# Differential attention: the eight narrowing key tiles of each diagonal laid out as five full-width steps

## The edit

The diagonal of a group becomes five steps of full width. Its 20 blocks (key tile, query block) are laid into the four 128-column positions of the five steps, so a head has 68 steps and each of them has one exponential of 2 x 512 columns and eight products. Steps 0, 2 and 3 of a diagonal hold the masked blocks; step 2 holds two of them, so its mask instruction covers two blocks. The last step holds only blocks of u = 3. A step of several key tiles has one score matmul for each of them. The 20 projection blocks, before four steps each, take four steps for K and three for V and Q, cut as 4+3+1, 3+3+2 and 4+4 units; their place in the head is shifted. The waits for K and V now stand at fixed steps of a group. The first gathers of a group's results wait for one step later than before, relative to the group's end, and the final scaling comes 7 steps after the group's end, not 9.

```diff
@@ -565,9 +565,15 @@
     t_ab = sig('t_ab')
     t_at = sig('t_at')
     BLK = ['k0', 'v0', 'q0', 'k1', 'v1', 'q1', 'k2', 'v2', 'k3', 'v3', 'q2', 'k4', 'v4', 'k5', 'v5', 'q3', 'k6', 'v6', 'k7', 'v7']
-    MEND = (8, 24, 48, 80)
-    FIRST = 54
+    MEND = (5, 18, 39, 68)
+    HS = 68
+    NS = 8 * HS
     UPF = 7
+    BSTART = []
+    for name in BLK:
+        BSTART.append(BSTART[-1] + blen if BSTART else -24)
+        blen = 4 if name[0] == 'k' else 3
+    PIECES = {'k': ((0, 4, 0), (4, 7, 0), (7, 8, 1)), 'v': ((0, 3, 0), (3, 6, 0), (6, 8, 1)), 'q': ((0, 4, 0), (4, 8, 0))}
 
     def kv(h, b):
         return 32 * h + sum(1 if x[0] == 'v' else 2 for x in BLK[:b + 1])
@@ -575,33 +581,58 @@
     def kvn(h, name):
         return kv(h, BLK.index(name))
 
-    def blk_at(g):
-        u = g - FIRST + 80
-        return u // 80, u % 80 // 4, u % 4
+    def piece_at(g):
+        for h in (g // HS, g // HS + 1):
+            for b, name in enumerate(BLK):
+                r = g - HS * h - BSTART[b]
+                if 0 <= r < len(PIECES[name[0]]) and h < 8 and (h or b >= UPF):
+                    return (h, b) + PIECES[name[0]][r]
+        return None
 
     def tile_of(T):
-        n = T % 80
-        m = 0 if n < 8 else 1 if n < 24 else 2 if n < 48 else 3
-        return T // 80, m, n - 4 * m * (m + 1)
+        n = T % HS
+        m = 0 if n < MEND[0] else 1 if n < MEND[1] else 2 if n < MEND[2] else 3
+        return T // HS, m, n - (MEND[m] - 8 * m - 5)
+
+    def diag_parts(m, d):
+
+        e = 8 * m
+        return (((e, 0, 4, 0),),
+                ((e + 1, 0, 4, 0),),
+                ((e + 2, 1, 4, 1), (e + 4, 2, 3, 0)),
+                ((e + 3, 1, 3, 1), (e + 5, 2, 3, 0), (e + 6, 3, 4, 3)),
+                ((e + 3, 3, 4, 0), (e + 4, 3, 4, 1), (e + 5, 3, 4, 2), (e + 7, 3, 4, 3)))[d]
+
+    def parts_of(T):
+
+        h, m, n = tile_of(T)
+        return ((n, 0, 4, 0),) if n < 8 * m else diag_parts(m, n - 8 * m)
+
+    def blocks_of(T):
+        return [(i, u, pos + u - u0) for i, u0, u1, pos in parts_of(T) for u in range(u0, u1)]
+
+    def is_masked(m, i, u):
+        return i == 8 * m + 2 * u
 
     def last_of(hm):
-        return 80 * (hm // 4) + MEND[hm % 4] - 1
+        return HS * (hm // 4) + MEND[hm % 4] - 1
 
     def closing_at(g, d):
         for m in range(4):
-            if (g - d) % 80 == MEND[m] - 1 and 0 <= g - d < 640:
-                return 4 * ((g - d) // 80) + m
+            if (g - d) % HS == MEND[m] - 1 and 0 <= g - d < NS:
+                return 4 * ((g - d) // HS) + m
         return None
 
-    def col0(m, i):
-        return (i - 8 * m) // 2 * 128 if i >= 8 * m else 0
-
     def masked(T):
-        h, m, i = tile_of(T)
-        return i >= 8 * m and i % 2 == 0
+        h, m, n = tile_of(T)
+        return n - 8 * m in (0, 2, 3)
 
     def masks_to(T):
         return sum(1 for t in range(T) if masked(t))
+
+    def uses_end(c):
+
+        return 68 if c >= 6 else 39 + 4 * c + 4
 
     def oreg(a, u):
         if u < 3:
@@ -695,16 +726,16 @@
             e.wait_ge(m_og.h, 48)
         if kind == 'v':
             if h:
-                e.wait_ge(t_av.h, 80 * (h - 1) + 52 + 4 * c)
+                e.wait_ge(t_av.h, HS * (h - 1) + uses_end(c))
             t_kv.on(e.tensor_copy(out=Vg[:, 4 * c:4 * c + 4, 0:128], in_=bk.rearrange("p (j d) -> p j d", j=4)))
         elif kind == 'k':
             if h:
-                e.wait_ge(t_s.h, 80 * (h - 1) + 52 + 4 * c)
+                e.wait_ge(t_s.h, HS * (h - 1) + uses_end(c))
             t_kv.on(e.tensor_copy(out=KTa[0:64, c * 512:(c + 1) * 512], in_=bk[0:64, :]))
             t_kv.on(e.tensor_copy(out=KTb[64:128, c * 512:(c + 1) * 512], in_=bk[64:128, :]))
         else:
             if h:
-                e.wait_ge(t_s.h, 80 * (h - 1) + MEND[c])
+                e.wait_ge(t_s.h, HS * (h - 1) + MEND[c])
             t_kv.on(e.tensor_copy(out=QTa[0:64, c * 512:(c + 1) * 512], in_=bk[0:64, :]))
...
@@ -1009,11 +1040,15 @@
 
     def attn_pool(e):
         def mask(T):
-            h, m, i = tile_of(T)
-            c0 = col0(m, i)
-            blk = Pb[T % 3][:, :, c0:c0 + 128]
+            h, m, n = tile_of(T)
+            at = [pos for i, u, pos in blocks_of(T) if is_masked(m, i, u)]
+            blk = Pb[T % 3][:, :, 128 * min(at):128 * max(at) + 128]
+            pattern = [[0, 2], [1, 128]]
+            if len(at) == 2:
+                blk = blk.rearrange("p a (b t) -> p a b t", b=2)
+                pattern = [[0, 2], [0, 2], [1, 128]]
             e.wait_ge(t_e.h, T + 1)
-            t_cm.on(e.affine_select(out=blk, in_=blk, pattern=[[0, 2], [1, 128]], compare_op=ALU.is_ge, fill=0.0, base=0,
+            t_cm.on(e.affine_select(out=blk, in_=blk, pattern=pattern, compare_op=ALU.is_ge, fill=0.0, base=0,
                                     channel_multiplier=-1))
...
@@ -1034,53 +1069,56 @@
 
     def attn_pe(e):
         def scores(T):
-            h, m, i = tile_of(T)
-            c0 = col0(m, i)
-            if i == 0:
+            h, m, n = tile_of(T)
+            if n == 0:
                 e.wait_ge(t_kv.h, kvn(h, 'q%d' % m))
                 e.wait_ge(qaug_ld[m].h, 32 * (h + 1))
-            if i % 4 == 0 and i // 8 == m:
-                e.wait_ge(t_kv.h, kvn(h, 'k%d' % (i // 4)))
+                e.wait_ge(t_kv.h, kvn(h, 'k%d' % (2 * m)))
+            if n == 8 * m + 2:
+                e.wait_ge(t_kv.h, kvn(h, 'k%d' % (2 * m + 1)))
             if T >= 2:
                 e.wait_ge(t_e.h, T - 1)
             for a in range(2):
                 KTx, QTx = (KTb, QTb) if a else (KTa, QTa)
                 bk = bank(2 * (T % 2) + a)
-                ins = e.matmul(bk[:, c0:512], lhsT=KTx[:, i * 128:(i + 1) * 128], rhs=QTx[:, m * 512 + c0:(m + 1) * 512],
-                               start=True, stop=True)
+                for i, u0, u1, pos in parts_of(T):
+                    ins = e.matmul(bk[:, 128 * pos:128 * (pos + u1 - u0)], lhsT=KTx[:, i * 128:(i + 1) * 128],
+                                   rhs=QTx[:, m * 512 + 128 * u0:m * 512 + 128 * u1], start=True, stop=True)
             t_s.on(ins)
 
+        def product(T, i, u, pos, first, last):
+            for a in range(2):
+                ins = e.matmul(oreg(a, u), lhsT=Pb[T % 3][:, a, pos * 128:(pos + 1) * 128], rhs=Vg[:, i, 0:129],
+                               start=first and (u < 3 or a == 0), stop=last, skip_group_check=True)
+            return ins
+
         def products(T):
-            h, m, i = tile_of(T)
-            c0 = col0(m, i)
+            h, m, n = tile_of(T)
             hm = 4 * h + m
-            if i % 4 == 0 and i // 8 == m:
-                e.wait_ge(t_kv.h, kvn(h, 'v%d' % (i // 4)))
+            if n == 8 * m:
+                e.wait_ge(t_kv.h, kvn(h, 'v%d' % (2 * m)))
+            if n == 8 * m + 2:
+                e.wait_ge(t_kv.h, kvn(h, 'v%d' % (2 * m + 1)))
             if T == 0:
                 e.wait_ge(t_kv.h, kv(0, UPF - 1))
                 e.wait_ge(t_one.h, 1)
-            if i == 0 and hm:
+            if n == 0 and hm:
                 e.wait_ge(t_oc.h, 3 * hm - 1)
             e.wait_ge(t_e.h, T + 1)
-            dg = masked(T)
-            u0 = c0 // 128 + (1 if dg else 0)
-            for u in range(u0, 4):
-                for a in range(2):
-                    if i == 0 and hm and u == 3 and a == 0:
-                        e.wait_ge(t_oc.h, 3 * hm)
-                    ins = e.matmul(oreg(a, u), lhsT=Pb[T % 3][:, a, u * 128:(u + 1) * 128], rhs=Vg[:, i, 0:129],
-                                   start=(i == 0 and (u == u0 or (u == 3 and a == 0))), stop=(i == 8 * m + 2 * u + 1),
-                                   skip_group_check=True)
-            if not dg:
+            todo = [x for x in blocks_of(T) if not is_masked(m, x[0], x[1])]
+            for k, (i, u, pos) in enumerate(todo):
+                if n == 0 and hm and u == 3:
+                    e.wait_ge(t_oc.h, 3 * hm)
+                ins = product(T, i, u, pos, n == 0 and (k == 0 or u == 3), i == 8 * m + (1, 3, 3, 7)[u])
+            if not masked(T):
                 t_av.on(ins)
 
         def diagonal(T):
-            h, m, i = tile_of(T)
-            u = col0(m, i) // 128
+            h, m, n = tile_of(T)
             e.wait_ge(t_cm.h, masks_to(T) + 1)
-            for a in range(2):
-                ins = e.matmul(oreg(a, u), lhsT=Pb[T % 3][:, a, u * 128:(u + 1) * 128], rhs=Vg[:, i, 0:129],
-                               start=False, stop=False, skip_group_check=True)
+            for i, u, pos in blocks_of(T):
+                if is_masked(m, i, u):
+                    ins = product(T, i, u, pos, False, False)
             t_av.on(ins)
 
         e.wait_ge(kaug_ld.h, 64)
@@ -1089,17 +1127,17 @@
         e.wait_ge(m_oe.h, 64)
         e.wait_ge(m_t.h, 64)
         scores(1)
-        for T in range(640):
-            if T + 2 < 640:
+        for T in range(NS):
+            if T + 2 < NS:
                 scores(T + 2)
             if T and masked(T - 1):
 ```

(47 more changed lines are left out.)

## The program it belongs to

```python
def one_block(args):                       # q_blocks of 128 queries
    qb, start = args
    qpos = start + jnp.arange(Q_BLOCK)
    dist = qpos[:, None] - key_pos[None, :]
    causal = dist >= 0
    bias = -slopes[:, None, None] * dist.astype(f32)
    s = jnp.einsum('bhmqd,bhmkd->bhmqk', qb, k) + bias[None, :, None]
    s = jnp.where(causal, s, -jnp.inf)
    p = jax.nn.softmax(s, axis=-1)
    a = p[:, :, 0] - lam_full * p[:, :, 1]
    return jnp.einsum('bhqk,bhkd->bhqd', a, vf)
```

## Where the time went without the edit

| | before |
|---|---|
| time, median of 3 | 1928.94 us (1928.31 to 1929.44) |
| profiled execution, slowest core | 1938.8 us |
| TensorE busy, whole span | 1835.9 us (95%) |
| ScalarE busy | 1009.1 us (52%) |
| VectorE busy | 850.3 us (44%) |
| GpSimd busy | 503.8 us (26%) |
| attention stage, 403 to 1201 us | 798 us |
| in that stage: TensorE, ScalarE, VectorE busy | 757.2, 571.2, 364.5 us |
| chain that ended last: share of TensorE | 87% |
| mean granted TensorE clock, die 0 and die 1 | 0.990 and 0.982 |

### Its profile

One profiled execution on the slowest core, in us unless ns is written; L12 is line 12 of the kernel. 1 busy time (PEld: TensorE's weight loads), 2 busy tenths in 40 slices (PEclk: granted clock), 3 DMA queues, 4 the chain that ended last, 5 costly groups with the idle time before them and its releaser, 6 DMA issues.

```text
span 1938.8 us, 43299 instructions; the slowest of 8 cores (1918.0 to 1938.8 us)
## 1 busy us (share of the span) xinstructions
PE 1835.9 (95%) x14635; PEld 1153.8 (60%) x14818; DVE 850.3 (44%) x1614; ACT 1009.1 (52%) x1631; POOL 503.8 (26%) x861
## 2 busy tenths in 40 slices
PE   3699999999999999999999999999999999999998
PEld 3577777867676767666666766444444444444443
DVE  5867777754544444444444453211145030312216
ACT  5676666657676767677766766212134203021134
POOL 2256665620201010111110101222202505143240
PEclk9799999999999999999999999999999999999999
DMA  9722431310101010101010010322286622222004
GB/s 252 205 33 38 79 60 30 54 27 7 24 8 21 8 24 8 24 7 21 10 21 10 5 26 15 64 44 44 34 192 144 97 35 44 44 44 44 1 12 163
DMA packets 103523, 97.96 MB, mean 51 GB/s; under 512 B 74936, under 2 KB 75704, under 8 KB 103184
## 3 DMA queue, kind: packets, MB, share of 16 engines
q0 software_dynamic: 22528, 41.74, 14.0%
q1 hardware_dynamic: 80784, 53.44, 10.7%
HBM read 111.97 MB, written 8.39 MB: 62 GB/s over the span
## 4 chain that ended last, share of the span: by engine, by line
PE 87%; DVE 5%; issue 3%; DMA 3%; ACT 1%; SPq 0%; POOL 0%; DVEq 0%; ACTq 0%; POOLq 0%
PE psum L1443 12%; PE psum L1298 12%; PE psum L1455 11%; PE psum L1071 11%; PE psum L1049 11%; PE psum L676 6%; PE psum L673 5%; PE psum L795 5%; PE psum L482 4%; PE psum L1369 3%; PE psum L678 3%; PE psum L812 2%; DMA big<-xl 2%; DMA big<-big 1%; PE psum L1082 1%
## 5 line engine op out<-in xcount | busy, mean ns | idle before, releaser
L1117 ACT ACTIVATE big<-psum 128x1024 bf16<-128x1024 f32 (+3 forms) x640 | 561.8, 895 | 217.9 <-PE psum L1049 138.3
L1071 PE MATMUL psum<-big 128*128 128x129 bf16 x4096 | 331.5, 220 | 0.0
L1071 PEld LDWEIGHTS psum<-big 128*128 128x128 bf16 x4096 | 274.2, 98 | 89.0 <-issue 0.6
L1049 PE MATMUL psum<-big 128*128 128x512 bf16 (+3 forms) x1160 | 313.8, 344 | 11.4 <-ACT big L1117 2.8
L1466 ACT ACTIVATE big<-psum 128x512 f32<-128x512 f32 x128 | 76.4, 597 | 313.4 <-PE psum L1443 304.2
L1492 DVE TENSOR_TENSOR big<-psum,big 128x512 f32<-128x512 f32 x128 | 88.4, 691 | 339.7 <-PE psum L1455 339.7
L1016 POOL TENSOR_SCALAR_AFFINE_SELECT big<-big 128x256 bf16<-128x256 bf16 x128 | 55.7, 435 | 695.5 <-ACT big L1117 695.5
L1443 PE MATMUL psum<-big 128*128 128x512 bf16 x1004 | 225.4, 385 | 1.1
L1298 PE MATMUL psum<-big 128*128 128x512 bf16 x1008 | 223.2, 381 | 0.9
L1455 PE MATMUL psum<-big 128*128 128x512 bf16 x1003 | 220.6, 379 | 1.1
L1418 POOL TENSOR_TENSOR big<-big 128x512 bf16<-128x512 f32 x128 | 133.5, 1044 | 204.0 <-ACT big L1466 203.9
(11 more groups left out here) (141 smaller groups left out, 2184.6 us busy)
## 6 DMA issues: line engine op xcount, KB each, us to landing
big<-xl SPq DMA_DIRECT2D x48, 512.0 KB, 9.6
big<-w POOLq DMA_DIRECT2D x8, 2048.0 KB, 17.3
big<-w_blk POOLq DMA_DIRECT2D x48, 256.0 KB, 6.4
out<-big SPq DMA_DIRECT2D x16, 512.0 KB, 2.6
big<-w_vo POOLq DMA_DIRECT2D x8, 512.0 KB, 11.5
big<-w_am POOLq DMA_DIRECT2D x16, 256.0 KB, 8.3
big<-big SPq DMA_TRANSPOSE x172, 2.4
big<-vb SPq DMA_DIRECT2D x5, 512.0 KB, 9.5
```

The costliest lines, as they stand in the source:

```text
L1049: ins = e.matmul(bk[:, c0:512], lhsT=KTx[:, i * 128:(i + 1) * 128], rhs=QTx[:, m * 512 + c0:(m + 1) * 512], start=True, stop=True)
L1071: ins = e.matmul(oreg(a, u), lhsT=Pb[T % 3][:, a, u * 128:(u + 1) * 128], rhs=Vg[:, i, 0:129], start=(i == 0 and (u == u0 or (u == 3 and a ...
L1117: t_e.on(e.activation(out=Pb[T % 3][:, :, c0:512], in_=psum[:, 2 * (T % 2):2 * (T % 2) + 2, c0:512], func=AF.Exp, scale=0.125))
```

## Measured

Change in run time: +0.37%.

| | before | after |
|---|---|---|
| time, median of 7 | 1929.44 us | 1936.35 us |
| ratio after to before, 95% interval | | 1.0037 (1.0027 to 1.0047) |
| profiled execution, slowest core | 1938.8 us | 1934.4 us |
| TensorE, ScalarE, VectorE, GpSimd busy | 1835.9, 1009.1, 850.3, 503.8 us | 1823.8, 993.3, 848.9, 493.3 us |
| chain that ended last: share of TensorE | 87% | 89% |

The kernel became slower by 0.4%. The spans of the two profiled executions are not compared: die 1 was granted 0.982 in the one before and 0.991 in the one after. Over the attention stage the granted clock rounds to 1.00 in both.

A forecast was written before the change was run, and what follows sets the result against it. TensorE was taken to bound the attention; heads falling from 99.75 to 97.5 us save 18 us over eight, less 1 to 3 us in the last head, net about -15 us: 1914 us, range 1900 to 1928.

The forecast's parts named there:

- TensorE bounds the stage: Attention stage: TensorE limits it, busy 757 of 798 us at full clock, against ScalarE's 571 us.
- the exponentials saved: Attention stage, ScalarE: 12 exponentials a head are saved, but off the path, so they bring no gain.
- A full step without projection: Attention head: a full-width step without projection work takes 0.89 us.
- what a head needs without gaps: Attention head: 68 full steps at 0.89 us and 20 projection blocks at 1.73 us give 95.1 us, against 99.75 us taken.
- the narrow steps of the diagonals: Diagonals: 4.6 us a head, 1.2 us a diagonal, are lost there and mostly go with steps of equal width.
- its deductions: Attention heads: added waits of 2.4 us a head bring 95.1 to 97.5 us, leaving the stage a saving of 18 us.
- the 0.68 us: PSUM bank of the projections: idle part of the 2.1 us from a block's last unit to the next block.
- The late K block: First scores of group 2: they wait for K block 4's drain of about 2.1 us, losing about 1.5 us a head.
- The gather at the head's end: End of a head: the later gather costs about 0.5 us.
- masks and other group ends: Attention head: masks and the other group ends together cost 0.4 us.
- that last head: Last head: steps without projection go by the exponentials, and wide ones cost 1 to 3 us more.
- The rival of the prediction: 20 light steps a head take about 1.35 us, not 0.97, adding 7 us a head; near 1965 us; slower: chance 0.07.

## Review

### Why the prediction was wrong

The prediction said 1914 us and a gain of 15 us; measured were 1936.35 against 1929.44 us, a loss of 7 us (ratio 1.0037, 1.0027 to 1.0047).

**What set the outcome.** The change added a 14.5 us wait of TensorE for VectorE: the first scores of query group 2 wait for K block 4, whose last unit is projected one step earlier and which the scores read only 16 steps into the group. It comes 8 times with 1.8 us each. With this wait alone put off to the step where the block is read, the time fell from 1936.35 to 1923.47 us, under that of the kernel before. It was foreseen, at 1.5 us a head; it decided the sign because the saving it was set against was far smaller than foreseen.

**Where the steps held.** TensorE bounds the stage, and the exponentials saved were off its path: ScalarE was busy 15 us less in the stage, and the stage got no shorter. A full step without projection takes 0.89 us after as before (scores at 661.45 and 662.34 us).

**The step that failed: where a head loses its time.** The prediction took what a head needs without gaps, 95.1 us, from a head's mean of 99.75 us and put all of the rest, 4.6 us, down to the narrow steps of the diagonals, which the change removes. Half of it was something that the change leaves alone. When a group ends, VectorE does its closing work (reciprocals, differences, square, row sum, gain) in one run of up to 5.8 us; a V block that TensorE has finished meanwhile is drained only after it, and as all projections share one PSUM bank, TensorE waits. Before, these waits were 13.1 + 4.9 = 18.0 us; after, with the blocks at other steps, 11.6 + 5.0 = 16.6 us. The kernel before with nothing changed but the place of that closing work, VectorE's and ScalarE's, took 1911.9 us, 18 us less, with all its narrow steps. With the closing work spread in both kernels, and the K wait put off in the packed one, the packed kernel took 1902.3 us and the unpacked one 1911.9 us, 9.6 us apart, of which 9 us lie in the attention stage (779.5 and 770.6 us). The packed one of the two still has the 7.8 us of waits for the gathers that the change brought; without them the saving in the stage would be about 17 us (an estimate, 8.9 + 7.8), where the prediction had 37 us (8 times 4.6) before its deductions. Of these 17 us, 10.0 are the waits of 5.3 + 4.7 us for the drains of K and Q blocks (the 0.68 us that the prediction had read at a head's end is one of them), and about 7 us no listed wait names. Whether they went by the equal width of the steps or by the new cut and places of the projections is not shown.

The base was off as well. In these two kernels a head with projections took 97.4 us packed, 1.1 of it waits for the gather, and 98.4 us unpacked, 1.3 of it waits for drains. Without the listed waits that leaves 96.3 and 97.1 us: the narrow steps as such cost about 0.8 us a head there, not 4.6, and the 95.1 us of a head without gaps was about 1 us too low.

**Mis-sized terms.** The late K block was set at 1.5 us a head and measured 1.8: from the last unit to the scores it took 2.4 us (736.73 to 739.16 us), not 2.1. The gather at the head's end was set at 0.5 us and measured 1.1 us (7.8 us in all): in the head that ends there VectorE still drains a K block until 711.5 us and starts the gather only at 711.6 us; no run took these waits away. Of the 0.4 us a head for masks and other group ends nothing shows: TensorE has no listed wait for GpSimd in the kernel after. The sum had no term at all for a drain behind the closing work; in the kernel after, where a V block has three steps, it costs 1.6 us ahead of a Q block and 0.7 us ahead of a K block, once a head each (1.9 and 0.7 us before). The head's mean of 99.75 us was also a poor base: it mixes six heads of 101.2 us with a last one of 91.2 us without projections. And that last head was expected to lose 1 to 3 us, and gained 2.3 us (91.2 to 88.9); why is not shown.

**The rival of the prediction** (light steps go at the pace of an exponential plus a hand-over, 1.35 us each, and the time ends near 1965 us) didn't come: TensorE waits 2.5 us in all for ScalarE, 2.1 of them at the start of the stage, and a light step between heavy ones takes the 0.89 us above. Where light steps follow each other for long, at the end of the last head, the exponentials do run without a gap, 21 of them in 20.21 us, but at 0.96 us each, with no hand-over between them:

```profile
1186.22 20.21 ACT L1153 ACTIVATE big<-psum 128x1024 bf16<-128x1024 f32 x21
```

**How it could have been read.** The list of waits of the kernel before names in its first line the loss that the change leaves alone: 13.1 us for the V drain in 7 waits of up to 1.9 us, one a head. The prediction derived the loss from a difference of two sums and looked at one head end only. The Trainium skill, page "Perfetto Trace Analysis", section "Identifying Performance Opportunities", says to look for the gaps on the bounding engine and for the semaphore that each waits on, and adds that a gap which keeps returning can mean too few buffers in SBUF or PSUM; the trace agrees as to the gap that returns, the same 1.9 us once a head on the one PSUM bank of the projections. Here it went without a second bank, when the closing work of VectorE and ScalarE moved; no run tried a second bank. The same section warns that the busy share of the matmuls is a poor measure of TensorE's headroom. Here too the trace agrees: TensorE was busy 757.1 us in the stage of 803 us of the kernel after, with 41.0 us of waits, and 760.5 us in the one of 771 us of the fastest kernel, with the same matmuls.

### What to carry to other kernels

Before a gain is put down to the shape of the work, take the waits of the bounding engine one by one, with how often each comes in a period and what its releaser did in the meantime; a queue that works in order can hold back a short drain behind a long piece of work that no one waits for. When blocks are moved to other steps, check each producer against the first step that waits for it, and wait at the step that reads the data, not at the start of the group. And when part of a chain is put off, every engine that has the rest of it at a fixed place must be put off too: here, with the K wait put off, moving VectorE's part alone cost 18 us (1923.5 to 1941.9 us), some 7 of them by four falls of the granted clock (an estimate: a head with a fall took about 2 us longer than one without), and moving both parts gained 21 us (1923.5 to 1902.3 us).

### What was unexpected of the hardware

The same idle time at the start of the stage was followed by different clocks. In the kernel before and in the kernel after, TensorE stands 2.1 us there until the first exponential is done. Busy time by stretch, of the kernel after (the last three numbers: granted clock, share and rate of the DMA):

```profile
403.00:406.00 3.00, 2.01 (x9) 0.74 (x8) 2.33 (x4) 1.28 (x1) 0.37 (x1) 1.00 0.01 1
406.00:409.00 3.00, 1.82 (x15) 1.61 (x16) 0.00 (x0) 2.79 (x3) 1.80 (x4) 0.72 0.70 109
409.00:412.00 3.00, 3.00 (x40) 2.88 (x38) 0.00 (x0) 1.10 (x2) 0.64 (x1) 0.71 0.86 152
```

and of the kernel before:

```profile
406.00:409.00 3.00, 2.94 (x40) 2.41 (x41) 0.00 (x0) 2.81 (x4) 1.04 (x3) 1.00 1.14 177
409.00:412.00 3.00, 2.90 (x46) 2.58 (x45) 0.90 (x2) 1.36 (x3) 0.87 (x3) 1.00 0.46 79
```

A clock of 0.72 and 0.71 over 6 us, thus a part of them at 1.2 GHz, costs about 1.7 us (6 us less 0.715 times 6); the kernel before lost as much later, in its seventh head (102.6 us for 100.9). So about 2 us of a comparison of single traces is chance here, and the medians decide.

With VectorE's part of the closing work moved alone (and the K wait as the change has it) the falls became frequent: TensorE stood 1.9 to 2.0 us for a late exponential in each of the eight heads, and in four of them the granted clock went down behind it (0.90 and 0.53 over 6 us in one, 0.61 and 0.83 in another), while in the others it stayed at 1.00. The heads with a fall took about 1.3 us longer. In the kernel before, which stands 1.88 us once a head for the V drain, it fell behind one of seven. What decides whether the clock falls behind such a stand is not shown.

That ScalarE's two closing instructions of 0.20 us each can cost so much was not expected either. In the kernel with VectorE's part moved alone they stand in its queue between exponentials, and 31 waits of up to 2.3 us for the row sum delayed the exponentials behind them: 56.4 us on ScalarE, and 22.4 us of TensorE's waits are for those exponentials.
